# The hidden rows of the experts: the low part made in the PSUM bank by a product, and copied by ScalarE

### What does this kernel compute?

```python
def run_block(args):
    e, toks = args
    xb = x_pad[toks]                                   # 128 x 1024
    h = jax.nn.silu(xb @ w1[e]) * (xb @ w3[e])         # 128 x 512
    return h @ w2[e]                                   # 128 x 1024
```

### What does the change do?

After the four turns, bank 4 holds the hidden rows' transpose. ScalarE copies the high part out as before. TensorE then adds the product of a diagonal of -1 (`minus`) and `hT_hi` to the same bank, after the third w1 unit of the next expert, so that the bank holds the low part. ScalarE copies that out, in place of VectorE's subtraction from the bank. The turns are written as products with only the first one starting the bank. `minus` is made once a layer, in memory that it shares with `until`, a matrix that the routing has used up by then. In the last pass the new product stands after the first rows added to the tokens.

```diff
+        with ExitStack() as late:
+            until = sb("until", [P, P], F32R, late)
+        minus, every = s7("minus", [P, P], F32R), s7("every", [P, P], F32R)
...
                 for k in range(4):
-                    last = pe.transpose(bank[4][:, k * P:k * P + P], hs[:, k * P:k * P + P], ident)
+                    last = pe.matmul(bank[4][:, k * P:k * P + P], hs[:, k * P:k * P + P], ident, start=k == 0, stop=True, is_transpose=True, skip_group_check=k > 0)
                 return last
+
+            def hidden_rest(e):
+                T.eng.wait_ge(h_hi.sem, h_hi.at(T, e + 1))
+                pe.matmul(bank[4][:], minus[:], flat(hT_hi[:]), start=False, stop=True, skip_group_check=True).then_inc(h_tr.sem, h_tr.up(T))
...
                     up_unit(0, e, 2)
+                    if e == 1:
+                        T.eng.wait_ge(a_step.sem, T.alone(a_step.at(T, 5)))
+                    if e:
+                        hidden_rest(e - 1)
                     up_unit(0, e, 3)
...
                     if e == NE:
                         added(1, False)
+                        hidden_rest(NE - 1)
                     T.eng.wait_ge(h_lo.sem, h_lo.at(T, e))
...
             def hidden_high(e):
-                A.eng.wait_ge(h_tr.sem, h_tr.at(A, e + 1))
+                A.eng.wait_ge(h_tr.sem, h_tr.at(A, 2 * e + 1))
                 act.activation(flat(hT_hi[:]), bank[4][:], ACT.Copy).then_inc(h_hi.sem, h_hi.up(A))
+
+            def hidden_low(e):
+                A.eng.wait_ge(h_tr.sem, h_tr.at(A, 2 * e + 2))
+                act.activation(flat(hT_lo[:]), bank[4][:], ACT.Copy).then_inc(h_lo.sem, h_lo.up(A))
...
+            A.eng.wait_ge(rt_mm.sem, A.alone(rt_mm.at(A, 2)))
+            act.activation(minus[:], ident[:], ACT.Copy, scale=-1.0).then_inc(a_step.sem, a_step.up(A))
             x_high(0)
...
                 if (w, k) == (0, 1) and e:
                     hidden_high(e - 1)
+                if (w, k) == (0, 2) and e:
+                    hidden_low(e - 1)
...
                 if (w, e, k) == (1, NE - 1, 3):
                     hidden_high(NE - 1)
+                    hidden_low(NE - 1)
...
-            def hidden_low(e):
-                V.eng.wait_ge(h_hi.sem, h_hi.at(V, e + 1))
-                v.tensor_tensor(flat(hT_lo[:]), bank[4][:], flat(hT_hi[:]).bitcast(F32), SUB).then_inc(h_lo.sem, h_lo.up(V))
-
...
-                if (w, k) == (0, 1) and e:
-                    hidden_low(e - 1)
...
-                if (w, e, k) == (1, NE - 1, 3):
-                    hidden_low(NE - 1)
```

More of the change, by code:

```diff
@@ L120 @@
     "x_tr": (0, 0, 33),
-    "h_tr": (0, 0, 17),
+    "h_tr": (0, 0, 33),
     "norm_tr": (4, 16, 16),
@@ L155 @@
     "la_part": (0, 4, 0),
-    "a_step": (0, 30, 9),
+    "a_step": (0, 30, 10),
     "gv_ev": (0, 8, 4),
@@ L1876, in build @@
         lower, slot_o = s7("lower", [P, 4, 4]), s7("slot_o", [P, 2 * NT, NE], F32R)
-        until, every = s7("until", [P, P], F32R), s7("every", [P, P], F32R)
+        with ExitStack() as late:
+            until = sb("until", [P, P], F32R, late)
+        minus, every = s7("minus", [P, P], F32R), s7("every", [P, P], F32R)
         rank8, first8, over8 = (s7(n, [P, 2 * NT]) for n in ("rank8", "first8", "over8"))
@@ L2720, in scalar2 @@
             norm_a(A, 1, squares=yb[1], summed=rows_summed)
-            for ended in (x_hi, act_h, h_hi, y_ev, gt_sig):
+            for ended in (x_hi, act_h, h_hi, h_lo, y_ev, gt_sig):
                 act.nop().then_inc(ended.sem, ended.up(A))
@@ L3167, in vector2 @@
             norm_v(V, 1, None, experts_added)
-            for ended in (x_lo, h_val, h_lo, gt_use, gt_use):
+            for ended in (x_lo, h_val, gt_use, gt_use):
                 v.nop().then_inc(ended.sem, ended.up(V))
```

### Where does the old version spend its time?

The page is one execution under the profiler, slowest core; times in us unless marked ns, Lnnn a source line. Parts: engine busy times, 40 slices in busy tenths (PEclk is TensorE's granted clock), DMA queues, the critical chain, the costliest instruction groups (busy, mean ns, idle before and its releaser), DMA issues.

```text
span 2969.5 us, 45884 instructions
## 1 busy us (share of the span) xinstructions
PE 2876.1 (97%) x13756; PEld 2330.4 (78%) x13756; DVE 1758.2 (59%) x2691; ACT 1472.9 (50%) x2226; POOL 1125.9 (38%) x667
## 2 busy tenths in 40 slices
PE   6999999999999999999999999999999999989998
PEld 5777888887778888877877877888768878878786
DVE  4785434035765442157654268999567643379997
ACT  3545555235555554212445236888413454248886
POOL 2323444543132444655644541111556544601102
PEclk9999999999999999999999999999999999999999
DMA  4213333432122333534322357999633322459997
GB/s 131 72 43 92 92 99 96 166 94 84 50 82 89 95 95 127 168 102 108 106 72 63 91 184 272 411 397 408 163 97 114 86 65 73 143 209 405 396 409 236
DMA packets 374727, 466.57 MB, mean 157 GB/s; under 512 B 31335, under 2 KB 278177, under 8 KB 374497
## 3 DMA queue, kind: packets, MB, share of 16 engines
q1 hardware_dynamic: 350656, 392.04, 39.4%
q0 software_dynamic: 14944, 53.01, 5.5%
q10 hardware_dynamic: 8896, 18.77, 2.2%
HBM read 423.09 MB, written 33.55 MB: 154 GB/s over the span
## 4 chain that ended last, share of the span: by engine, by line
PE 58%; issue 23%; POOL 9%; DVE 6%; ACT 2%; DMA 1%; ACTq 1%; POOLq 0%; SPq 0%; DVEq 0%
PE bank L489 9%; PE bank L490 8%; POOL unit_lo L409 7%; PE bank L2231 4%; PE bank L2383 3%; PE bank L2384 3%; PE bank L2387 3%; PE bank L859 2%; PE bank L2397 2%; PE bank L2401 2%; PE bank L2398 2%; PE bank L1072 2%; PE bank L983 1%; PE bank L986 1%; PE bank L984 1%
## 5 line engine op out<-in xcount | busy, mean ns | idle before, releaser
L409 POOL TENSOR_TENSOR unit_lo<-unit_raw,unit_hi 128x1024 fp32r<-128x1024 f32 (+1 forms) x186 | 445.0, 2395 | 730.7 <-ACT unit_hi L402 730.7
L489 PE MATMUL bank<-xT_hi,unit_hi 128*128 128x512 f32 (+1 forms) x1776 | 689.0, 392 | 4.0 <-ACT cosA L2591 1.8
L490 PE MATMUL bank<-xT_lo,unit_hi 128*128 128x512 f32 (+1 forms) x1776 | 667.0, 379 | 0.0
L489 PEld LDWEIGHTS bank<-xT_hi,unit_hi 128*128 128x128 f32 x1776 | 335.8, 189 | 90.5 <-issue 21.0
L490 PEld LDWEIGHTS bank<-xT_lo,unit_hi 128*128 128x128 f32 x1776 | 336.1, 189 | 64.1 <-issue 5.6
L402 ACT ACTIVATE unit_hi<-unit_raw 128x1024 fp32r<-128x1024 f32 (+1 forms) x186 | 194.8, 1047 | 376.5 <-PE bank L859 152.8
L394 POOL TENSOR_TENSOR unit_lo<-unit_raw,unit_hi 128x1024 fp32r<-128x1024 f32 (+2 forms) x158 | 326.1, 2064 | 13.2
L392 POOL TENSOR_SCALAR unit_hi<-unit_raw 128x1024 fp32r<-128x1024 f32 (+2 forms) x158 | 150.4, 952 | 443.9 <-PE bank L2231 256.1
L474 DVE TENSOR_TENSOR wt_lo<-wt,wt_hi 128x1024 fp32r<-128x1024 f32 x192 | 237.8, 1269 | 32.5 <-ACT wt_hi L469 30.3
L859 PE MATMUL bank<-xT_hi,unit_lo 128*128 128x512 f32 x976 | 241.1, 389 | 0.0
L474 DVE TENSOR_TENSOR xT_lo<-wt,xT_hi 128x1024 fp32r<-128x1024 f32 x192 | 232.5, 1219 | 6.6 <-ACT xT_hi L469 0.6
(11 more groups left out here) (589 smaller groups left out, 6192.0 us busy)
## 6 DMA issues: line engine op xcount, KB each, us to landing
wt<-in_w SPq DMA_DIRECT2D x384, 512.0 KB, 6.8
unit_raw<-in_w_in SPq DMA_DIRECT2D x272, 256.0 KB, 3.1
unit_raw<-in_w_ffn_up SPq DMA_DIRECT2D x176, 256.0 KB, 3.2
unit_raw<-in_w_ffn_down SPq DMA_DIRECT2D x88, 256.0 KB, 3.1
unit_raw<-in_w_out SPq DMA_DIRECT2D x64, 256.0 KB, 2.9
y_rows<-yb POOLq DMA_DIRECT2D x28, 512.0 KB, 7.0
y_rows<-zeros POOLq DMA_DIRECT2D x24, 512.0 KB, 5.2
unit_raw<-in_w_br SPq DMA_DIRECT2D x96, 128.0 KB, 2.3
```

What stands on the lines that cost most here:

```text
L409: pool.eng.tensor_tensor(lo, raw, hi.bitcast(F32), SUB).then_inc(self.split, 1)
L489: pe.matmul(out, wh, xh, start=first, stop=False)
L490: pe.matmul(out, wh, xl, start=False, stop=False)
```

### How long did it take before?

| | |
|---|---|
| time, median of 3 runs | 2966.84 us (2966.52 to 2970.3) |
| profiled execution, own time | 2971.51 us |
| its span in the trace | 2969.5 us |
| TensorE products busy | 2876.1 us (97%) |
| TensorE weight loads busy | 2330.4 us (78%) |
| VectorE busy | 1758.2 us (59%) |
| ScalarE busy | 1472.9 us (50%) |
| GpSimd busy | 1125.9 us (38%) |
| mean granted TensorE clock | 0.993 of full |

### Did it help?

Change in run time: +0.19%.

The kernel after takes 2972.55 us (median of 14 runs, 2970.98 to 2974.65), the kernel before 2966.71 us (14 runs beside them, 2963.42 to 2970.3). The ratio is 1.0019, 95% interval 1.0012 to 1.0027: 5.8 us slower, just on the near side of 0.2%. The two profiled executions differ less (spans 2969.5 and 2970.8 us). The one of before was at the slow end of its runs, and reached its first expert pass 4 us later than the one of after, in stages that the change doesn't touch (from 668 to 674 us, for one, its granted clock was 0.72, against 1.00 in the one of after); so the expert stretches are compared by themselves here.

A forecast was written before the change was run, and what follows sets the result against it. The prediction took TensorE to bound the kernel where the change acts (busy 234.88 of 239 us in the second layer's expert stretch). 7.3 - 4.5 + 0.8 = +3.6 us gave 2970.5 us, 8 times in 10 between 2963 and 2976.

The forecast's parts named there:

- The product's price: In each of the 32 expert passes TensorE gets one more product of 512 columns at 0.23 us: +7.3 us.
- What comes back: TensorE's weight loads waited 5.6 us in 12 experts for the low part; most of that goes: -4.5 us.
- The last passes: In each layer's last pass, high copy, product and low copy run in series with little to hide behind: +0.8 us in all.
- VectorE's relief: VectorE loses a 0.68 us subtraction per expert; its idle time before the gated hidden rows swallows this.
- the wait for the gated rows: TensorE's loads wait 5.1 us in the second layer for VectorE's gated hidden rows; this was to stay.
- The idle time meant: Before the gated hidden rows VectorE idles 0.87 us until ScalarE has the weights' high part; the lateness arises after it.

### Why was the prediction right, and where a step was off?

**The main cause.** The change puts one more product of 512 columns per expert pass on TensorE, the engine that bounds the stretch, to take a subtraction off VectorE, which doesn't. A bare product of that size put into the kernel before, with nothing else changed, made it 4.3 us slower (2971.61 against 2967.32 us; +5.2 us in the trace from the first turn of the hidden rows to the last, both layers together). The kernel after takes 544.0 us in these stretches, the one before 538.4, and the kernel after without its product 535.5: the product, with the wait that it brings, makes the 8.5 us between the first and the last of these, and the rest of the change gives back 2.9 us. With the product the whole kernel is 5.8 us slower (2972.55 against 2966.71 us), where 3.6 us were forecast. So the direction, the main cause and the size within the range (2970.5 us was named, 2963 to 2976) were right, and the forecast was low by 2 to 3 us. The measured time without the product, 2961.05 us, is no fair measure of it: about 3.1 us of its lead come from a fall of TensorE's granted clock right behind the expert passes (mean 0.83 over 10 us) that is in every other trace here and not in that one (1.00).

**The product's price.** It was put at 0.23 us, the distance of two products' starts, times 32: 7.3 us. The trace gives 0.26 us: a quiet pass (one in which TensorE doesn't wait for the hidden rows' low part) grew from 17.73 to 17.99 us with the bare product. In the kernel before, the bare product cost nothing in the other 12 passes, where it ran while TensorE would have waited for the low part. In the kernel after, the four late passes of each layer no longer have that wait, and pay too (74.1 us together, against 73.1 without the product): 28 passes in all. 28 x 0.26 is again 7.3 us. The number held by luck, by two small misses that cancel.

**What comes back.** It was said that 4.5 us of the waits for the low part would go. The whole gain sits in four passes per layer, where the gated rows come late: with the product left out these take 73.1 instead of 74.8 us together, so 1.7 us per layer, 3.5 us in all. The term was too large by 1 us. It was taken from the idle time of the weight loads, 5.6 us in 12 cases. Four of these, 2.7 us, belong to the last two passes of each layer, where the wait didn't go (0.43 and 0.92 us in the second layer before, 0.38 and 1.00 us after). The eight others, 2.9 us, went. The passes gained 0.6 us more than that idle time, so it is only a rough measure of what a wait costs.

**The last passes.** 0.8 us was added for the longer chain of high copy, product and low copy. The last pass of each layer paid 0.46 us (2.07 to 2.53 us from the hidden turns to the down products), 0.9 us for both, close to it. The pass ahead of it was overlooked. It has no turns of gathered rows to cover the low copy, which ScalarE makes behind the high part of a weight unit: +0.28 us in each layer (16.85 to 17.13), and with the product left out still +0.25 us. Together 1.5 us instead of 0.8.

**The step that was missing: a new wait.** Nothing was counted for the product's own wait for the high part. In 22 of the 32 passes, the quiet ones above all, its weight load idles some 0.24 us (5.2 us in all), because ScalarE copies the high part only after the 1.06 us copy of a weight unit that it starts 0.2 us after the first turn, before the turns are done. With the order of these two on ScalarE exchanged, the wait vanished in 20 of the 22, the pass fell from 18.04 to 17.99 us, and the stretches from first to last turn took 1.2 us less in both layers together. The Trainium skill, "TensorE: Matmul & The Clock Gate", section "Architectural detail: the array is 16× 32×32, not 1× 128×128", calls ScalarE's queue strictly first in, first out, and says that TensorE can pull weight loads ahead of running products. The trace agrees with both: the copy of the high part starts at 2736.95 us, as the weight unit's copy that began at 2735.99 ends, and a load starts together with the product ahead of its own, 0.23 us early (2736.93 and 2736.92 us). The load stood 0.23 us but the pass lost only some 0.06 us. That the lead of the loads covered the rest fits these rows, but no run varied it.

**VectorE's relief.** It was said that VectorE's idle time swallows the 0.68 us, and that the wait for the gated rows stays. Both held. A subtraction of the old size, its result unread, put back on VectorE in 30 of the 32 passes changed nothing (2972.49 against 2972.55 us, and 543.9 against 544.0 us between first and last turn of both layers), and the weight loads waited 10.1 us for the gated rows before, 10.1 us after and 10.2 us with the extra subtraction. The idle time meant, 0.87 us before the late rows, was only one place. Before the change, VectorE went from the subtraction (2739.72 us) to the low parts of two weight units without a stop:

```profile
2739.72 0.68 DVE L3092 TENSOR_TENSOR hT_lo<-bank,hT_hi 128x512 fp32r<-128x512 f32 x1
2740.32 2.35 DVE L474 TENSOR_TENSOR xT_lo<-wt,xT_hi 128x1024 fp32r<-128x1024 f32 x2
```

After it, VectorE idles 0.45 us between these two, waiting for ScalarE's high part of the second, and then 0.88 us at the old place:

```profile
2738.91 1.23 DVE L474 TENSOR_TENSOR xT_lo<-wt,xT_hi 128x1024 fp32r<-128x1024 f32 x1
2740.58 1.22 DVE L474 TENSOR_TENSOR xT_lo<-wt,xT_hi 128x1024 fp32r<-128x1024 f32 x1 [0.45 <-ACT xT_hi L469]
...
2749.05 3.21 DVE L474 TENSOR_TENSOR wt_lo<-wt,wt_hi 128x1024 fp32r<-128x1024 f32 x2 [0.88 <-ACT wt_hi L469]
```

These are VectorE's rows of the kernel after, in the order of its timeline. ScalarE in turn waits for TensorE to free the slot (0.29 us before the copy of a weight unit at 2737.82 us, for one), so the feed goes at TensorE's pace there; an engine that is 93% busy (222.29 of 239 us) was still not the one to relieve.

**The sum.** Per the traces: +7.3 us for the product in 28 passes, +1.2 us for its wait, -3.5 us in the late passes, +0.6 us in the passes without turns, +0.9 us in the last ones: +6.5 us, which is also the sum of the pass lengths. The runs gave +5.8 us (3.6 to 8.0).

What stays open: why the gated rows come late four times in the middle of each layer. Of VectorE's 384 subtractions of 128x1024 for weights, 376 take about 1.2 us and eight take 2.1 or 2.5 us. The eight stand right ahead of these late rows, and in all six traces they are the ones beside which GpSimd scales 128x1024 numbers. Before the change, for one:

```profile
2787.04 2.51 DVE L474 TENSOR_TENSOR wt_lo<-wt,wt_hi 128x1024 fp32r<-128x1024 f32 x1 [0.88 <-ACT wt_hi L469]
...
2787.40 1.06 POOL L2074 TENSOR_SCALAR h<-h 128x1024 f32<-128x1024 f32 x1
```

That the scaling is the cause isn't shown, as all kernels have it and no run left it out or moved it. Open too is why the granted clock doesn't fall behind the expert passes when the product is left out.

### What carries over to other kernels?

Work moved to the engine that bounds a stretch must free more waits of that engine than it adds: count the waits that end last there, pass by pass, and not the idle time listed for one instruction group. VectorE, 93% busy but waiting for its input in every pass, was no limit here; the sign of it was that its idle time sat between the relieved work and the next thing that the bounding engine wanted from it. And a new step that reads another engine's output needs that output ahead of the long work in that engine's queue, or it adds a wait of its own. Where a piece is left out to find its price, compare the stretch and not only the time: about half of the 6.3 us by which the kernel without the product was faster came from the granted clock behind that stretch.

### What did the hardware show that was not expected?

- A product of 128x128 by 512 columns in fp32r cost 0.26 us of the pass, though its neighbours start 0.23 us apart (17.73 to 17.99 us with one bare product per pass, at a granted clock of 1.00, the 2.4 GHz level).
- A weight load that came 0.23 us late cost a pass only about 0.06 us (18.04 us with the late load, 17.99 without).
- A subtraction of 128x1024 on VectorE took 2.5 us (once a layer 2.1 us) with a scaling of 128x1024 on GpSimd beside it, 8 times in each trace, and about 1.2 us in the 376 other cases.
- Right behind each layer's expert passes, in which TensorE ran at a granted clock of 1.00 and was then idle for 2.2 us, the granted clock fell (mean 0.83 over the next 10 us in the second layer of the kernel before) and cost about 1.6 us a layer, in five traces of six. In the sixth, without the product, it stayed at 1.00, after the same 2.2 us.
- The quiet passes repeat within 0.03 us across both layers in the kernel before and with the bare product (in the kernel after they lie between 18.03 and 18.12 us), while whole executions of one kernel spread by 4 to 7 us; differences of 1 us in the stretch are plain in the trace and lost in the time.
